# A hybrid mLSTM and pooling encoder layer: another place in the work order for convolutions, pooling sums, x loads, background loads and column sums, and the last squares summed on TensorE

**Trace summary.** The page is one execution under the profiler, slowest core; times in us unless marked ns, Lnnn a source line. Parts: engine busy times, 40 slices in busy tenths (PEclk is TensorE's granted clock), DMA queues, the critical chain, the costliest instruction groups (busy, mean ns, idle before and its releaser), DMA issues.

```text
span 5602.4 us, 81939 instructions; the slowest of 8 cores (5520.1 to 5602.4 us)
## 1 busy us (share of the span) xinstructions
PE 5001.5 (89%) x23883; PEld 2258.8 (40%) x23883; DVE 3074.0 (55%) x5547; ACT 2077.3 (37%) x3848; POOL 2282.7 (41%) x2306
## 2 busy tenths in 40 slices
PE   6798999899999888888888888887999999999997
PEld 2243334344444433444443444343444444444443
DVE  5454545545555365656555655554555655655553
ACT  3333433334334233333333333333443443443442
POOL 3443434434344234443334433334444444444442
PEclk8899999999999989999999999998999999999999
DMA  9886878766666622223222222213575675675664
GB/s 204 210 221 181 224 186 203 223 182 207 196 198 205 207 86 72 77 76 84 66 80 70 78 78 77 71 51 114 165 227 168 207 227 163 211 228 159 217 205 139
DMA packets 231857, 873.97 MB, mean 156 GB/s; under 512 B 28800, under 2 KB 93696, under 8 KB 217344
## 3 DMA queue, kind: packets, MB, share of 16 engines
q1 hardware_dynamic: 204784, 821.53, 46.4%
q0 software_dynamic: 26640, 47.19, 6.0%
HBM read 737.73 MB, written 190.67 MB: 166 GB/s over the span
## 4 chain that ended last, share of the span: by engine, by line
PE 58%; DVE 11%; DMA 10%; POOL 8%; issue 7%; ACT 4%; SPq 1%; DVEq 1%; POOLq 0%; ACTq 0%
PE ps L746 29%; PE ps L760 17%; PE ps L726 6%; DVE ca L1246 5%; DMA ring<-gscr 4%; PE ps L884 3%; DMA ring<-dscr 2%; POOL ub L1470 2%; POOL hid L1414 2%; PE ps L893 1%; ACT ca L996 1%; DVE gbuf L1054 1%; DMA gscr<-ring 1%; DMA rsd<-rsm 1%; ACT zc L992 1%
## 5 line engine op out<-in xcount | busy, mean ns | idle before, releaser
L746 PE MATMUL ps<-xn,ring 128*128 128x512 bf16 x9856 | 2227.4, 387 | 191.4 <-DVE gbuf L1054 78.8
L746 PEld LDWEIGHTS ps<-xn,ring 128*128 128x128 bf16 x9856 | 964.5, 99 | 1434.2 <-issue 366.4
L1414 POOL TENSOR_TENSOR hid<-gbuf 128x512 bf16<-128x512 f32 x704 | 909.3, 1318 | 988.8 <-ACT gbuf L920 977.5
L760 PE MATMUL ps<-hid,ring 128*128 128x512 bf16 x4928 | 1090.2, 384 | 49.2 <-DMA ring<-dscr 45.7
L1054 DVE TENSOR_TENSOR gbuf<-gbuf,ps 128x512 f32<-128x512 f32 x1056 | 715.5, 686 | 613.8 <-PE ps L746 593.6
L910 ACT COPY gbuf<-ps 128x512 f32<-128x512 f32 x1056 | 605.8, 587 | 624.6 <-PE ps L746 497.9
L1395 POOL TENSOR_TENSOR acc<-acc,sqt 128x512 f32<-128x512 f32 x372 | 444.2, 1194 | 808.9 <-ACT sqt L936 774.7
L760 PEld LDWEIGHTS ps<-hid,ring 128*128 128x128 bf16 x4928 | 485.7, 99 | 646.2 <-issue 81.3
L1138 DVE SCALAR_TENSOR_TENSOR xs<-ps,xs 128x512 f32<-128x512 f32 x512 | 347.6, 690 | 548.6 <-PE ps L760 543.1
L726 PE MATMUL ps<-xnM,w_g 128*128 128x512 bf16 x2048 | 486.1, 394 | 0.0
L914 ACT ACTIVATE gbuf<-gbuf 128x512 f32<-128x512 f32 x352 | 221.8, 630 | 675.4 <-DVE gbuf L1054 674.4
(11 more groups left out here) (161 smaller groups left out, 4729.6 us busy)
## 6 DMA issues: line engine op xcount, KB each, us to landing
ring<-gscr SPq DMA_DIRECT2D x330, 896.0 KB, 6.5
ring<-dscr SPq DMA_DIRECT2D x224, 704.0 KB, 4.8
xs<-x SPq DMA_DIRECT2D x31, 2048.0 KB, 13.6
x<-xs SPq DMA_DIRECT2D x32, 1024.0 KB, 9.6
out<-xs SPq DMA_DIRECT2D x64, 512.0 KB, 7.2
hid<-x SPq DMA_DIRECT2D x14, 2048.0 KB, 12.1
gscr<-ring SPq DMA_DIRECT2D x22, 896.0 KB, 9.1
xm<-xs SPq DMA_DIRECT2D x16, 1024.0 KB, 8.2
```

Source lines behind the costliest of these rows:

```text
L746: mm = e.matmul(PS(b), ring[:, n % NRING, (q % 7) * 512 + k * 128:(q % 7) * 512 + (k + 1) * 128], xn[:, k, MOVING[P], :], start=k == 0 and ...
L760: mm = e.matmul(PS(b), ring[:, n % NRING, c:c + 128], hid[:, k, MOVING[P], :], start=k == 0 and P not in (6, 5, 3), stop=k == ND - 1, skip ...
L1414: e.tensor_tensor(hid[:, d, v, :], GB(t), GB(t2), ALU.mult).then_inc(*done("g_hid", ("hmul", f, p, d, tok, m), ("hid", f, p, v, d) if v != ...
```

**Timings so far.**

- time of three runs: 5599.73, 5810.9, 6025.15 us
- the profiled execution's own time: 5604.77 us
- its span (slowest core, core 1): 5602.4 us
- cores: 5520.1 to 5602.4 us
- PE busy: 5001.5 us (89%)
- DVE, POOL, ACT busy: 3074.0, 2282.7, 2077.3 us
- DMA: mean 156 GB/s
- PE share of the chain that ended last: 58%

**Computes.**

```python
def swiglu_ffn(x, w_gu, w_down):
    gate, up = jnp.split(x @ w_gu, 2, axis=-1)
    return (jax.nn.silu(gate) * up) @ w_down
...
def multiscale_pool(u):
    """Trailing-window mean (windows 2/4/8/16, one per channel group) minus the token."""
...
def hybrid_mixer(h, w_in, b_in, conv_qk, head_norm_g, p_a, w_pool, pool_scale, p_b, w_out):
    z = h @ w_in + b_in        # [q|k, v, o, u_pool, gate_A, gate_B, i, f]
...
    qk = jax.nn.silu(causal_depthwise_conv(qk, conv_qk))      # width 4
    q, k = jnp.split(qk, 2, axis=-1)
    y_a = mlstm_chunkwise(q.reshape(hs), k.reshape(hs), v.reshape(hs), i_pre, f_pre)
...
    y_a = (y_a * lax.rsqrt(jnp.mean(y_a * y_a, axis=-1, keepdims=True) + NORM_EPS)).reshape(b_sz, s_len, D_MLSTM)
    y_a = (y_a * head_norm_g.astype(jnp.float32) * jax.nn.sigmoid(o.astype(jnp.float32))).astype(h.dtype)
    pooled = multiscale_pool(u)
    y_b = jnp.einsum("bsgc,gcd->bsgd", pooled.astype(h.dtype), w_pool).reshape(b_sz, s_len, D_POOL) * pool_scale
    merged = jax.nn.sigmoid(gate_a) * (y_a @ p_a) + jax.nn.sigmoid(gate_b) * (y_b @ p_b)
    return merged @ w_out
...
    for l in range(DEPTH):     # DEPTH 1, x (8, 8192, 1024) float32, D_FF 2816
        x = x + FFN_RES_WEIGHT * swiglu_ffn(rms_norm(x, ffn1_norm_g[l]), ffn1_w_gu[l], ffn1_w_down[l])
        x = x + hybrid_mixer(rms_norm(x, mix_norm_g[l]), ...)
        x = x + FFN_RES_WEIGHT * swiglu_ffn(rms_norm(x, ffn2_norm_g[l]), ffn2_w_gu[l], ffn2_w_down[l])
    return rms_norm(x, final_norm_g)
```

**Patch.** In the mixer the eight q/k blocks of a tile stand every third or fourth step (four of them among the output blocks of the tile before, where six stood), and the silu of each is queued one step later; the pooling sums of a group, which stood as one piece in GpSimd's queue, are queued level by level in successive steps; the last u, v, o and gate blocks and the last T move accordingly. In the FFNs the loads of x and of the residual are split into quarters, most of them a few steps apart; the fourth hidden operand (`hT4`), column sums, their stores and loads, the final scaling of the pass before and part of the squares stand some steps later; the background loads of mixer weights come at d of 7 and more instead of each even d. In the last pass of the second FFN the squares of the output are summed by matrices of ones into two banks, and the root is taken on ScalarE for both tiles, the first of them scaled while the last product runs.

```diff
@@ -91,6 +91,7 @@
     o = Order()
     ev, later = o.ev, o.later
     nunit = {"n": 0, "loaded": 0}
+    last_sum = []
 
     units = []
     for f in range(2):
@@ -127,12 +128,12 @@
     def colsum(f, p, b, what, a):
         bk = o.bank(7)
         ev("colsum", f, p, b, what, a, bk)
-        later(1, "rsstore", f, p, b, what)
-        later(2, "rsload", f, p, b, what)
-
-    def rootact(f, p, b, bk=None):
-
-        ev("rootact", f, p, b, bk or o.bank(7), bk is None)
+        later(3, "rsstore", f, p, b, what)
+        later(7, "rsload", f, p, b, what)
+
+    def rootact(f, p, b, what):
+
+        ev("rootact", f, p, b, what, o.bank(7), True)
 
     def apply_in(f, p, b, step, per):
         for n, k in enumerate((0, 4, 1, 5, 2, 6, 3, 7)):
@@ -193,22 +194,24 @@
                     nunit["n"] += 1
                     load_unit()
                 o.step()
-            later(3, "hT4", f, p, d)
+            later(8 if d < ND - 1 else 3, "hT4", f, p, d)
             base[d] = o.now
             if d == 0 and p > 0:
 
-                later(5, colsum, f, p - 1, 1, "out", 1)
+                later(9, colsum, f, p - 1, 1, "out", 1)
                 for k in range(KC):
-                    later(8 + 3 * k, "fin", f, p - 1, 0, k)
-                    later(30 + 3 * k, "fin", f, p - 1, 1, k)
-                later(42, "residual", f, p)
+                    later(9 + 3 * k, "fin", f, p - 1, 0, k)
+                    later(34 + 3 * k, "fin", f, p - 1, 1, k)
+                for q in range(4):
+                    later(44 + 4 * q, "residual", f, p, q)
             if f == 0 and p == 0:
                 side_first(d)
             elif d == 5 and not last:
-                xload(f, p + 1, 0, "slot")
+                for q in range(4):
+                    later(1 + 5 * q, "xload", f, p + 1, 0, ("slot", q))
             if d == 6 and (f or p) and not last:
-                norm_in(f, p + 1, 0, 3, 3)
-            if f == 0 and 1 <= p < NP - 1 and d % 2 == 0:
+                norm_in(f, p + 1, 0, 5, 3)
+            if f == 0 and 1 <= p < NP - 1 and d >= 7:
                 bg_next()
 
         X = [o.bank(b) for b in range(4)]
@@ -232,25 +235,44 @@
                     load_unit()
                 o.step()
             if P == 2:
-                norm_out(f, p, 0, range(0, 4), 1, 1)
-                ev("xpart", f, p, 0, 0)
+                if f == 1 and last:
+                    asum = o.bank(7)
+                    for k in range(4):
+                        later(1 + k, "sqp", f, p, 0, "out", k, asum, k == 0, False)
+                else:
+                    norm_out(f, p, 0, range(0, 4), 1, 1)
+                later(3, "xpart", f, p, 0, 0)
                 if not last:
-                    xload(f, p + 1, 1, "temp")
+                    for q in range(4):
+                        later(q // 2 + 1, "xload", f, p + 1, 1, ("temp", q)) if q > 1 else ev("xload", f, p + 1, 1, ("temp", q))
                     for k in range(KC):
                         later(5 + k // 2, "sq", f, p + 1, 1, "in", k, 0)
-                    later(10, rootact, f, p + 1, 1)
+                    later(10, rootact, f, p + 1, 1, "in")
                     apply_in(f, p + 1, 1, 12, 2)
                     combos(f, p + 1, 16)
-            if P == 4:
+            if P == 4 and f == 1 and last:
+
+                for n, k in enumerate(range(4, 8)):
+                    later(1 + n // 2, "sqp", f, p, 0, "out", k, asum, False, k == 7)
+                later(3, "rootact", f, p, 0, "out", asum, False)
+                bsum = o.bank(4 + ybank % 3)
+                last_sum.append(bsum)
+                for n, k in enumerate(range(4, 8)):
+                    later(3 + n // 3, "sqp", f, p, 1, "out", k, bsum, n == 0, False)
+                for k in range(KC):
+                    later(4 + k // 4, "fin", f, p, 0, k)
+            elif P == 4:
                 norm_out(f, p, 0, range(4, 8), 1, 1)
                 later(6, colsum, f, p, 0, "out", 1)
                 later(1, "xpart", f, p, 0, 4)
-                for k in range(4):
-                    later(7 + k, "sq", f, p, 1, "out", 4 + k, 1)
+                if f == 0 or not last:
+                    for k in range(4):
+                        later(7 + 2 * k, "sq", f, p, 1, "out", 4 + k, 1)
                 later(3, "xpart", f, p, 1, 4)
             if P == 3:
-                for k in range(4):
-                    later(7 + k, "sq", f, p, 1, "out", k, 1)
+                if f == 0 or not last:
+                    for k in range(4):
+                        later(11 + 2 * k, "sq", f, p, 1, "out", k, 1)
                 later(1, "xpart", f, p, 1, 0)
 
     nbg = {"n": 0}
@@ -288,8 +310,8 @@
     roots = [o.bank(7), o.bank(6)]
     for b in range(2):
         for k in range(KC):
-            ev("sqp", 0, 0, b, k, roots[b])
-        rootact(0, 0, b, roots[b])
+            ev("sqp", 0, 0, b, "in", k, roots[b], k == 0, k == KC - 1)
+        ev("rootact", 0, 0, b, "in", roots[b], False)
     for b in range(2):
         for k in (0, 4, 1, 5, 2, 6, 3, 7):
             ev("apply", 0, 0, b, k)
@@ -312,13 +334,11 @@
     for p in range(NP):
         ffn(1, p)
 
-    for n in range(12):
+    for n in range(3):
         o.step()
-    colsum(1, NP - 1, 1, "out", 1)
-    for _ in range(3):
-        o.step()
-    for k in range(KC):
-        ev("fin", 1, NP - 1, 0, k)
+    for k in range(4):
+        ev("sqp", 1, NP - 1, 1, "out", k, last_sum[0], False, k == 3)
+    ev("rootact", 1, NP - 1, 1, "out", last_sum[0], False)
     for k in range(KC):
         ev("fin", 1, NP - 1, 1, k)
     assert not o.waiting, o.waiting
@@ -354,7 +374,7 @@
         if i == 0 or i > 13:
             return
         for n, u in enumerate(preps[(i - 1) * 34 // 13:i * 34 // 13]):
-            later(4 + 17 * n, prep, u)
+            later(14 + 15 * n, prep, u)
 
     def qk(i, ch):
         r = o.turn("z")
@@ -363,7 +383,7 @@
 
     def conv(i, ch, r):
         ev("conv", i, ch, r)
-        later(1, "qsilu", i, ch)
+        later(2 if ch < 7 else 1, "qsilu", i, ch)
 
     def gates(i):
         ev("gates", i, mbank())
@@ -385,8 +405,10 @@
         later(1, pool, i, g)
 
     def pool(i, g):
-        ev("pool", i, g)
-        later(3 + (g > 1), "yb", i, g)
+        ev("poolhalo", i, g)
+        for lv in range(g + 1):
+            later(lv, "pool", i, g, lv) if lv else ev("pool", i, g, 0)
+        later(3 + g, "yb", i, g)
 
     def oo(i, c):
         ev("o", i, c, mbank(), o.turn("tmp"))
@@ -431,28 +453,30 @@
     for i in range(NT):
         if i == 0:
 
-            later(13, colsum, 0, NP - 1, 1, "out", 1)
+            later(20, colsum, 0, NP - 1, 1, "out", 1)
             for k in range(KC):
-                later(10 + k, "fin", 0, NP - 1, 0, k)
-                later(21 + k, "fin", 0, NP - 1, 1, k)
+                later(13 + k, "fin", 0, NP - 1, 0, k)
+                later(31 + k, "fin", 0, NP - 1, 1, k)
             ev("xmload", 0)
             ev("wmix", "late")
-            later(19, "wmix", "last")
-            later(30, "wmix", "end")
-            run((gates, 0), (qk, 0, 0), (qk, 0, 1), (qk, 0, 2), (gs, 0), (qk, 0, 3), (gm, 0), (qk, 0, 4), (gend, 0), (qk, 0, 5))
+            later(22, "wmix", "last")
+            later(40, "wmix", "end")
+            run((gates, 0), (qk, 0, 0), (qk, 0, 1), (gs, 0), (qk, 0, 2), (gm, 0), (qk, 0, 3), (gend, 0))
         side(i)
         ev("xsload", i, 0)
         ev("xsload", i, 1)
         gl = [(g, i, c) for n in range(8) for c in (8 + n, n)]
-        run((qk, i, 6), (u, i, 0), (qk, i, 7), (oo, i, 0), (u, i, 1), (oo, i, 1), (v, i, 0), (oo, i, 2))
+        G2 = lambda: (gl.pop(0), gl.pop(0))
+        run((qk, i, 4), (u, i, 0), (oo, i, 0), (qk, i, 5), (u, i, 1), (oo, i, 1), (qk, i, 6), (oo, i, 2), (v, i, 0), (qk, i, 7),
+            (u, i, 2), (v, i, 1), (oo, i, 3))
         ev("weigh", i, 0)
-        run((SK, i, 0), (v, i, 1), (v, i, 2), (A, i, 0), (u, i, 2), (v, i, 3), (SK, i, 1), (oo, i, 3), gl.pop(0), (TT, i, 0))
-        run((A, i, 1), gl.pop(0), gl.pop(0), (SK, i, 2), (u, i, 3), gl.pop(0), (TT, i, 1))
-        run((A, i, 2), gl.pop(0), gl.pop(0), (SK, i, 3), gl.pop(0), gl.pop(0), (TT, i, 2))
-        run((A, i, 3), gl.pop(0), gl.pop(0), gl.pop(0), gl.pop(0), gl.pop(0))
+        run((SK, i, 0), (v, i, 2), (v, i, 3), (A, i, 0), (u, i, 3), gl.pop(0), (SK, i, 1), *G2(), (TT, i, 0))
+        run((A, i, 1), *G2(), (SK, i, 2), *G2(), (TT, i, 1))
+        run((A, i, 2), *G2(), (SK, i, 3), *G2(), (TT, i, 2))
+        run((A, i, 3), *G2(), gl.pop(0))
         ev("xsload", i, 2)
         ev("xsload", i, 3)
-        run((TT, i, 3), gl.pop(0), gl.pop(0), gl.pop(0))
+        run(gl.pop(0), (TT, i, 3), gl.pop(0))
         assert not gl
         if i == NT - 1:
             nunit["open"] = True
@@ -464,12 +488,12 @@
             ev("xmload", i + 1)
             n = i + 1
             run((merge, i, 0), (merge, i, 1), (merge, i, 2), (merge, i, 3), (merge, i, 4), (merge, i, 5), (merge, i, 6), (merge, i, 7))
```

(96 more changed lines are left out.)

**Predicted.** The prediction took TensorE to bound the kernel nearly everywhere. Savings of 85 us in the mixer, 30 us in weight waits, 8 us from column sums and 15 us at the end sum to 138 us: 5605 to 5467 us, range 5390 to 5575.

**Effect.** Change in run time: +0.5%.

The changed kernel takes 1.005 times the time of the kernel before (95% interval 1.0029 to 1.0072): slightly slower, where 2.5% less was forecast. It took 5618.26 to 5622.97 us, and the kernel before 5577.35 to 5599.73 us; all times and ratios here leave out executions in which the cores of one die, or of both, ran slower at a lower granted clock, as cores 0 to 3 did in the profiled execution after (5701.6 to 5717.8 us at a mean clock of 0.93).

A forecast was written before the change was run, and what follows sets the result against it.

The forecast's parts named there:

- The mixer: Mixer: spreading the q/k blocks removes 60% of TensorE's waits for the last silu and the gate sum, 85 us.
- two waits of together some 145 us: Mixer, over 16 tiles: TensorE's waits at the first score matmuls for the last silu, and for the gate sum.
- The wait for the decayed state: Mixer: this wait, 68.3 us in 1500 us, stays, as the same four projections stand between two state updates.
- a spread convolution is done before the next begins: Mixer, VectorE's queue: once spread out, convolutions no longer crowd each other; basis of the 85 us gain.
- the last silu four blocks ahead of the scores: Mixer: with this distance and the silu's own chain remaining, only 60% of the two waits goes.
- The weights: First FFN: quartered x loads and moved background loads let weight loads through sooner, saving 30 of 87.5 us of waits.
- Later column sums: Both FFNs: queuing column sums later gives perhaps 8 us.
- The end: After the last addition: a square, small matmul, Ln, Exp and scaling replace GpSimd additions and a DRAM trip; 15 us less.
- The rival that was named: In-order queues only move idle time: half the mixer's gain returns, weight waits stay, 5540 us; within 2% had chance 0.37.

**Why the prediction was wrong.**

The forecast was 2.5% less time, in the sum 85 us from the mixer, 30 us from weight loads of the first FFN, 8 us from later column sums and 15 us at the end. The kernel became 0.5% slower.

**The main cause is a line that the forecast did not price.** The change queues the four sums that form the last hidden operands (`hT4`, 1.7 us of VectorE a block) 8 steps behind their block in place of 3. With that alone put back, the changed kernel took 0.9849 and, timed again, 0.9874 of the time before (0.9749 to 0.9949 and 0.9814 to 0.9934); with that alone done to the kernel before, it took 1.0104 (1.0061 to 1.0148). At 3 steps the sums waited for their products on an idle VectorE. At 8 steps they stand in front of the addition that the first silu needs; the four products on GpSimd start 1.5 us later, give their buffers back later, and TensorE waits for the next block's snaps (ScalarE's copies of half-formed sums out of PSUM): 161.5 us over the span in place of 40.3 us. The second FFN, which had nearly no other idle time, grew from 1671 to 1767 us and is 1667 to 1680 us with the line put back. The price is not even: a block with nothing else in these queues takes 12.27 us in place of 12.09 us, and the step from the eighth block of a pass to the ninth, where squares of the next tile stand, 16.53 us in place of 13.89 us; with the line put back it is 13.44 us. The failed step is thus one of omission: the FFN part was read as moves of loads and column sums that could only help, and what stands in front of what in VectorE's queue was not looked at. The Trainium skill, Perfetto Trace Analysis, section Optimization Strategy, says that the same gap repeating on the engine that should be saturated can mean too few buffers for the next tile. The trace agrees as far as the gap goes (119 waits on snaps, 1.4 us each), but the ten buffers were the same before the change, and what differed was when they came back.

**The mixer: a gain of half the size, and mostly not by the way forecast.** Forecast were 85 us, as 60% of two waits of together some 145 us. Measured are 45 us: the mixer from 1838 to 1812 us and the stretch behind it up to the second FFN from 71 to 52 us; the mixer's part alone gave 43 us and 0.9931 (0.9895 to 0.9966). But the two waits together did not shrink: they were 140.4 us before and are 150.7 us. One went as forecast, the gate sum from 55.2 to 2.9 us. The other went the wrong way: the scores waited 147.8 us for the last silu in place of 85.2 us. That a gain is left is in part luck. The wait for the decayed state, which was to stay, fell from 89.7 to 66.3 us, and the one for transposed outputs, 15.8 us, went. TensorE's busy time from the end of the first FFN to the start of the second fell by 24.0 us as well (1669.47 to 1645.47 us). One tile on core 4 shows where this can come from: a wait there cost more than its own length. Before, and then after:

```profile
2428.49 0.27 PE L816 MATMUL ps<-c,sm 128*16 128x128 f32 x1 [2.72 <-DVE sm L1209]
2428.62 2.76 PE L893 MATMUL ps<-mix,w_out 128*128 128x512 bf16 x8
2431.17 2.75 PE L726 MATMUL ps<-xnM,w_qk 128*128 128x512 bf16 x8
```

```profile
2522.01 0.27 PE L844 MATMUL ps<-c,sm 128*16 128x128 f32 x1
2522.12 1.89 PE L751 MATMUL ps<-xnM,w_qk 128*128 128x512 bf16 x8
```

Behind the 2.72 us of waiting the granted clock was 0.67 from 2428.5 to 2433.7 us, with 1.00 from 2412 to 2426 us and from 2437 to 2456 us, and two blocks took 2.76 and 2.75 us. With the wait gone it was 1.00 from 2521.9 to 2527 us, and a block took 1.89 us.

The failed steps of this term are two. The forecast took for granted that a spread convolution is done before the next begins, and had not looked at GpSimd: a small copy of three tokens, which each convolution needs, now stands behind pooling sums in GpSimd's queue, and VectorE waited 48.6 us for it in 1500 us (2.8 us before). With the copies queued a block earlier the scores waited 121.8 us and the mixer fell by another 33 us. It also placed the last silu four blocks ahead of the scores; in the trace three full blocks (u, v, o) stand between the last q/k block and the scores, where five stood. The silus queued a step later are not the reason: queued early again, the wait was 155.3 us and the mixer 1812 to 1824 us. What makes the other 37 us (121.8 - 85.2) was not isolated. By an estimate from the rows, two blocks fewer, of 1.73 us each, over 16 tiles are up to 55 us, enough for it; and in the trace each block's silu stands in front of the next block's bias on ScalarE in either order.

**The weights: forecast 30 us, likely more, not isolated.** With the late sums put back the first FFN took 1821 and 1816 us in the mean of eight cores (1813 and 1801 us in the two runs that changed the mixer besides), 1873 us before, but 1852 us in a run with the same FFN order as before. So the quarters, the later background loads and what else moved gave between 31 and 72 us. In the changed kernel itself the gain does not show (1877 us): there the late sums took it back. The waits for weights, 84.1 us before, are 24.2 us in the changed kernel and 22.9 us with the late sums put back, where the stage did get shorter. A low wait proves nothing by itself, though: in the kernel before with late sums alone it fell from 81.1 to 30.3 us in the first FFN, with no load changed and no gain in the stage.

**Later column sums: forecast 8 us, not seen.** In the second FFN TensorE waited 5.3 us for GpSimd's sums of squares before, 21.8 us in the changed kernel and 5.1 us with the late sums put back.

**The end: as forecast.** The last squares summed on TensorE and the root taken on ScalarE were to save GpSimd's additions and the trip through DRAM. From the last matmul of the down product to the end of the span 31.3 us became 15.4 us; forecast were 15 us less.

**The rival that was named** was that in-order queues only move idle time: in the mixer the scores would wait less, the state updates and transposed outputs more, and the time be 5540 us. In the mixer it came the other way round (147.8 us for the scores in place of 85.2 us, 66.3 us for the states in place of 89.7 us). It was the right kind of cause in the FFNs, where it was not looked for.

**What to carry to other kernels.**

Before believing in a reordering, list for every moved item what it now stands in front of in its own engine's queue, and who waits for that. A wait of an engine off the path costs nothing (192.9 us of VectorE here); take it away by queuing the work elsewhere, and the work can land ahead of something that is on the path. Price the tight stage first: in the second FFN TensorE was busy 1264.15 of 1300 us, so nearly all that was added to its waits came out as time. And a wait that shrinks is a gain only if its stage gets shorter.

**What was unexpected of the hardware.**

Instructions of VectorE and GpSimd that overlap can hold each other up. A bf16 sum of VectorE that takes 0.42 us in the median took 1.19 us at 4602.32 us, the longest of its line's 176, and a GpSimd addition that takes 1.16 us in the median took 1.41 us, where the two overlapped (core 4, after):

```profile
4602.32 1.19 DVE L1091 TENSOR_TENSOR hid<-hid 128x512 bf16<-128x512 bf16 x1
...
4601.83 1.41 POOL L1424 TENSOR_TENSOR acc<-acc,sqt 128x512 f32<-128x512 f32 x1 [5.00 <-ACT sqt L964]
```

The Trainium skill, SBUF — State Buffer, section "SBUF: two separate sides", states that a VectorE instruction with two inputs in SBUF and a GpSimd instruction that reads SBUF share a port pair, which the one that starts first holds until it ends. The rows agree: 1.19 us is 0.77 us over the usual, and the sum ended at 4603.51 us, 0.27 us after the GpSimd addition (4603.24 us). It does not make the difference between the two kernels in the blocks shown: the four products took 4.96 us before and 4.95 us after. With a scaling of VectorE beside them they took 5.85 us (before, from 4573.97 us).
